# Routing stage of a two-layer mixture-of-experts trunk: a buffer of its own for every stored row tile of h and of x

## The edit

Each of the five row tiles of h, and each of x, gets a buffer of its own (most of them in the upper part of `work`, where four weight pieces land later). ScalarE no longer waits for an earlier store before it copies a tile. SyncE waits instead, before the first piece of each of the four places in `work`, for the stores of h and, in layer 1, for those of x. The three first stores of x count on one semaphore and the two last on another; ScalarE ends the stage after the first three.

```diff
--- before.py
+++ after.py
@@ -235,16 +235,16 @@
         rowof = list_b[:, 2 * NT * P:2 * NT * (P + 2 * NL)].rearrange("p (i t) -> p i t", i=2 * NT)
         logit_rows = work[:, D:D + P]
 
-        htok = [ys[0], ys[1]]
+        htok = [work[:, n:n + D] for n in (11264, 15360, 16384, 17408)] + [ys[0]]
         yl = [[work[:, (2 * j + k) * D:(2 * j + k + 1) * D] for k in range(2)] for j in range(NT)]
         ysum_c = [work[:, (2 * NT + b) * D:(2 * NT + b + 1) * D] for b in range(2)]
 
-        x_row = [work[:, D:2 * D], work[:, 4 * D + 3 * F:5 * D + 3 * F]]
+        x_row = [work[:, D:2 * D], work[:, 4 * D + 3 * F:5 * D + 3 * F], ys[1], work[:, 12288:12288 + D], work[:, 13312:13312 + D]]
         gate_row = work[0:NS + 1, 5 * D + 4 * F:6 * D + 4 * F]
         x_last = [ring[3][:, j * D:(j + 1) * D] for j in range(NPT)] + [ring[4][:, 0:D]]
         gate_last = [ring[4][:, D:2 * D]] * NPT + [ring[4][:, 2 * D:3 * D]]
         final_row = ring[4][:, 3 * D:4 * D]
-        assert at <= WORK and 2 * NT * (P + 2 * NL) <= 6 * F
+        assert at <= 11264 and 2 * NT * (P + 2 * NL) <= 6 * F and len(htok) == len(x_row) == NT
 
         at = 0
         e2, at = area(at, DC * T)
@@ -443,8 +443,12 @@
                         sp.wait_ge(rt[l]["turn"], 2 * NT)
                     else:
                         sp.wait_ge(rt[l]["list_ready"], 2)
+                        for b in range(2):
+                            sp.wait_ge(rt[l][f"rows_stored{b}"], 16 * ((NT + 1 - b) // 2))
                         if l == 0:
                             sp.wait_ge(mod_done, DEPTH * NBATCH)
+                        else:
+                            sp.wait_ge(x_rows_stored[1], 16 * (NT - 3))
                     load_piece(l, expert[p], 2 * part + h, piece[x], piece_loaded[x])
 
             def wait_last_use(l, x):
@@ -493,8 +497,8 @@
             load_moe(1)
             load_overflow(1)
 
-            for b in range(2):
-                sp.wait_ge(x_rows_stored[b], 16 * ((NT + 1 - b) // 2))
+            sp.wait_ge(x_rows_stored[0], 16 * 3)
+            sp.wait_ge(x_rows_stored[1], 16 * (NT - 3))
             sp.wait_ge(gate_row_stored, 16)
             for x in (6, 7):
                 wait_last_use(1, x)
@@ -1019,14 +1023,12 @@
                         act.wait_ge(r["lmax"], l + 1)
                         act.activation(ex, lg, ACT.Exp).then_inc(r["ex"], 1)
                     w = TW[j]
-                    if j >= 2:
-                        act.wait_ge(r[f"rows_stored{j % 2}"], 16 * (j // 2))
                     for half in range(2):
                         act.wait_ge(r["turn"], 2 * j + half + 1)
-                        ins = act.copy(htok[j % 2][0:w, half * HALF:(half + 1) * HALF], bank[half][0:w, :])
+                        ins = act.copy(htok[j][0:w, half * HALF:(half + 1) * HALF], bank[half][0:w, :])
                         ins.then_inc(r["turn_out"], 1)
                     act.wait_ge(r["turn_out"], 2 * j + 2)
-                    act.dma_start(h_rows[l][j * P:j * P + w, :], htok[j % 2][0:w, :]).then_inc(r[f"rows_stored{j % 2}"], 16)
+                    act.dma_start(h_rows[l][j * P:j * P + w, :], htok[j][0:w, :]).then_inc(r[f"rows_stored{j % 2}"], 16)
                 if l == 0:
                     mod_rows(4)
                     mod_rows(5)
@@ -1038,18 +1040,15 @@
                     act.dma_start(gate_rows, gate_row).then_inc(gate_row_stored, 16)
                     for j in range(NT):
                         w = TW[j]
-                        if j >= 2:
-                            act.wait_ge(x_rows_stored[j % 2], 16 * (j // 2))
                         for half in range(2):
                             act.wait_ge(r["turn"], 2 * NT + 2 * j + half + 1)
-                            act.copy(x_row[j % 2][0:w, half * HALF:(half + 1) * HALF], bank[half][0:w, :]
+                            act.copy(x_row[j][0:w, half * HALF:(half + 1) * HALF], bank[half][0:w, :]
                                      ).then_inc(r["turn_out"], 1)
                         act.wait_ge(r["turn_out"], 2 * NT + 2 * j + 2)
-                        act.dma_start(x_rows[j * P:j * P + w, :], x_row[j % 2][0:w, :]).then_inc(x_rows_stored[j % 2], 16)
+                        act.dma_start(x_rows[j * P:j * P + w, :], x_row[j][0:w, :]).then_inc(x_rows_stored[0 if j < 3 else 1], 16)
 
                     act.wait_ge(gate_row_stored, 16)
-                    for b in range(2):
-                        act.wait_ge(x_rows_stored[b], 16 * ((NT + 1 - b) // 2))
+                    act.wait_ge(x_rows_stored[0], 16 * 3)
                 stage_end(act, "act")
 
                 def xe_copy(q, b, n, used):
```

## What the kernel has to compute

```python
def moe(h, router_w, router_b, w_gate, w_up, w_down):
    t = h.reshape(-1, D)
    scores = jax.nn.softmax(t @ router_w, axis=-1)              # 16 experts
    # the best group of 4 experts, then the top 2 inside it, weights normalised -> gates (t, 16)
    hg = jnp.einsum('td,edf->tef', t, w_gate)                   # D 1024, F 512
    hu = jnp.einsum('td,edf->tef', t, w_up)
    hid = jax.nn.silu(hg) * hu * gates[..., None]
    return jnp.einsum('tef,efd->td', hid, w_down)

for i in range(2):                                              # DEPTH
    mod = silu(c) @ w_mod[i] + b_mod[i]                         # shifts, scales and gates
    x = x + g1 * mixer_i(modulate(x, ...))                      # layer 0: pooling, layer 1: RG-LRU
    h2 = modulate(x, norm_g[i, 1], sh2, sc2)
    x = x + g2 * moe(h2, router_w, router_b, moe_w_gate[i], moe_w_up[i], moe_w_down[i])
y = rmsnorm(x, final_g)
```

## Baseline

| | us |
|---|---|
| median of 3 executions | 1063.77 (1062.96 to 1064.09) |
| the profiled execution's own time | 1061.93 |
| its span in the profile | 1060.0 |
| TensorE matmul busy | 867.9 (82%) |
| VectorE / ScalarE / GpSimd busy | 299.1 / 196.9 / 77.2 |
| DMA, mean over the span | 311.31 MB, 294 GB/s |

### Profiler output for the unedited kernel

One profiled execution on the slowest core, in us unless ns is written; L12 is line 12 of the kernel. 1 busy time (PEld: TensorE's weight loads), 2 busy tenths in 40 slices (PEclk: granted clock), 3 DMA queues, 4 the chain that ended last, 5 costly groups with the idle time before them and its releaser, 6 DMA issues.

```text
span 1060.0 us, 14091 instructions
## 1 busy us (share of the span) xinstructions
PE 867.9 (82%) x5770; PEld 445.8 (42%) x5770; DVE 299.1 (28%) x663; ACT 196.9 (19%) x355; POOL 77.2 (7%) x147
## 2 busy tenths in 40 slices
PE   2778688999999997259999969964599999999810
PEld 0533334443333332248888758843244333333200
DVE  2594660101111000534320166155111100101018
ACT  1220411001000000241111661252110000100014
POOL 1000010000100000000000000000100000110014
PEclk9989688999999999569999989977599999999965
DMA  8999989999999996792000000017999989999972
GB/s 270 414 416 421 417 322 420 422 420 420 417 419 421 420 421 262 261 378 92 1 0 1 1 1 1 6 48 278 424 421 408 327 325 404 422 420 421 420 282 104
DMA packets 58834, 311.31 MB, mean 294 GB/s; under 512 B 8173, under 2 KB 11549, under 8 KB 28041
## 3 DMA queue, kind: packets, MB, share of 16 engines
q1 hardware_dynamic: 43088, 272.42, 63.4%
q10 hardware_dynamic: 9345, 20.14, 5.3%
q0 software_dynamic: 6336, 17.83, 4.3%
HBM read 294.68 MB, written 21.28 MB: 298 GB/s over the span
## 4 chain that ended last, share of the span: by engine, by line
PE 42%; DMA 6%; DVE 4%; ACT 3%; SPq 1%; issue 1%; ACTq 0%; POOLq 0%; PEldq 0%; POOL 0%; PEld 0%; DVEq 0%
PE banks L655 13%; PE banks L854 11%; PE banks L677 6%; PE banks L888 3%; PE banks L896 3%; PE banks L871 3%; DMA ring<-in_moe_w_down_dram 3%; DMA x_rows<-work 1%; PE banks L624 1%; DVE work L1402 1%; SPq L422 1%; ACT hT L970 1%; DMA work<-h_rows,toks 1%; DVE work L1392 1%; PE banks L578 1%
## 5 line engine op out<-in xcount | busy, mean ns | idle before, releaser
L655 PE MATMUL banks<-ring,work 128*32 128x512 f32 (+1 forms) x1280 | 240.3, 593 | 2.7 <-DMA hT<-in_moe_w_up_dram 2.7
L677 PE MATMUL banks<-ring,work 128*32 128x512 f32 (+1 forms) x992 | 157.1, 600 | 3.1 <-DMA ring<-in_moe_w_down_dram 3.1
L854 PE MATMUL banks<-hT,ring 128*128 128x272 f32 x512 | 120.3, 398 | 7.4 <-ACTq L366 6.6
L655 PEld LDWEIGHTS banks<-ring,work 128*32 128x32 f32 (+1 forms) x1280 | 72.3, 118 | 115.9 <-issue 113.4
L655 PE MATMUL banks<-work 128*32 128x512 f32 (+1 forms) x592 | 113.6, 594 | 1.7 <-DMA work<-in_moe_w_up_dram 1.7
L854 PEld LDWEIGHTS banks<-hT,ring 128*128 128x128 f32 x512 | 98.3, 193 | 29.2 <-ACTq L366 6.8
L655 PE MATMUL banks<-hT,work 128*32 128x512 f32 (+1 forms) x368 | 91.7, 611 | 1.7 <-DVE work L1528 1.7
L677 PEld LDWEIGHTS banks<-ring,work 128*32 128x32 f32 (+1 forms) x992 | 51.5, 119 | 93.8 <-issue 91.5
L1545 DVE COPY work<-banks 128x512 f32<-128x512 f32 x22 | 15.2, 692 | 218.9 <-PE banks L677 218.9
L542 PE MATMUL banks<-ring,work 128*32 128x512 f32 x384 | 49.5, 657 | 18.7 <-DMA ring<-in_w_mod_dram 18.5
L1537 DVE TENSOR_TENSOR work<-work,banks 128x512 f32<-128x512 f32 x22 | 15.1, 688 | 144.7 <-PE banks L655 144.7
(11 more groups left out here) (253 smaller groups left out, 852.5 us busy)
## 6 DMA issues: line engine op xcount, KB each, us to landing
ring<-in_moe_w_down_dram SPq DMA_DIRECT2D x58, 1024.0 KB, 23.2
ring<-in_w_mod_dram SPq DMA_DIRECT2D x48, 1024.0 KB, 24.6
ring<-in_moe_w_up_dram SPq DMA_DIRECT2D x40, 1024.0 KB, 15.9
ring<-in_moe_w_gate_dram SPq DMA_DIRECT2D x36, 1024.0 KB, 15.7
work<-in_moe_w_up_dram SPq DMA_DIRECT2D x18, 1024.0 KB, 22.9
hT<-in_moe_w_gate_dram SPq DMA_DIRECT2D x14, 1024.0 KB, 15.9
work<-in_moe_w_gate_dram SPq DMA_DIRECT2D x14, 1024.0 KB, 18.3
work<-y_rows ACTq DMA_DIRECT2D x16, 512.0 KB, 6.7
```

Source lines behind the costliest of these rows:

```text
L655: last = pe.matmul(bank[part][c0:c0 + cn, :], xe[b][:, k, c0:c0 + cn], w[:, kk, :], start=(k == 0), stop=(k == DC - 1))
L677: last = pe.matmul(bank[2 + half][c0:c0 + cn, :], hidT[b][:, k, c0:c0 + cn], w[:, kk, half * HALF:(half + 1) * HALF], start=(k == 0), stop ...
L854: last = pe.matmul(bank[2 * (i % 2) + h][:, 0:H2], w[:, k, :], hT[:, k, h * H2:(h + 1) * H2], start=(k == 0), stop=(k == DC - 1))
```

## On the chip

The edit saved 1.0% of the run time.

| | before | after |
|---|---|---|
| median, us | 1063.57 (4 runs, 1062.96 to 1064.09) | 1052.59 (4 runs, 1051.95 to 1053.47) |
| ratio | | 0.9898, 95% interval 0.988 to 0.9915 |
| profiled execution's own time, span | 1061.93, 1060.0 | 1052.16, 1050.3 |

The kernel became 11.0 us faster; 10.3 us had been forecast. The two profiled executions differ by 9.8 us. The granted TensorE clock averaged 0.907 in both, so it is not what made the difference. First the page after, in 40 slices of 26.3 us: TensorE, DMA share and rate.

A forecast was written before the change was run, and what follows sets the result against it. In routing, TensorE's turns wait for ScalarE to copy and store; the saturated weight stream ends the stage. Layer 1's 9.6 less 1 gives 8.6 us, plus layer 0's 1.7 makes 10.3: 1053.5 us, range 1050.5 to 1059.5.

The forecast's parts named there:

- the list starts 9.6 us earlier: Layer 1 routing: with free rows x's five turns end near 732.7 us, so the list starts at about 732.9, not 742.51.
- stores and gather, in flight together, give back 1 us: Layer 1 routing: x's stores now overlap the gather in the DMA engines; an estimated 1 us lost, leaving 8.6 us.
- the rival it named, stores that hold back the gather: Layer 1: stores and gather slow each other, gather no earlier, work pieces 2 us late; 1066 us, chance of slower 0.03.
- all of the gain arrives, though the weight stream ends the stage: Layer 1 experts: an earlier first tile frees weight places earlier, so all 8.6 us should arrive, being under 14.
- a reserve of 14 us: Layer 1 weight stream, 814 to 894 us: about 14 us lost at 348 instead of 421 GB/s to places not yet freed.
- layer 0 brings 1.7 us: Layer 0 routing: last turn waited 1.57 us for ScalarE's copy before the modulation matmuls that free places; about 1.7 us arrive.
- The waits added ahead of the four weight places: Layer 1 weight stream: added waits of the last four places lie behind fourteen queued pieces; the stream's start hardly moves.

## Looking back

### Why the prediction was right, and what it missed

**The main cause.** TensorE works in the order of its queue, and in layer 1 the ten short matmuls that complete the routing list (which token goes to which place of which expert tile) were queued behind the five turns of x. (A turn is TensorE's transpose of one row tile of x, which ScalarE then copies out of PSUM and stores.) The turns were held by ScalarE, which had two row buffers and waited for the store of the row tile two before, 8.23 us and then 2.62 us, while the weights kept the DMA engines full (423 GB/s from 732 to 740 us). The list was therefore 10 us late for no reason of its own (begun at 742.51 us with its input ready at 732.44), and the gather of the first rows and the first expert tile with it. Five buffers for x alone, with the stage ended after three of the stores, gave 9.7 of the 11 us (ratio 0.9909, interval 0.9889 to 0.9929). With two buffers for x put back and everything else of the change kept, the time was 1061.26 us against 1049.52 us for the whole change on the same chip. So the buffers are needed; how much more hangs on the stage's end stands below.

**The forecast that the list starts 9.6 us earlier: right in size, wrong in what releases it.** Counted from the first copy of a row of x, the list began after 16.81 us before and 6.84 us after, 9.97 us earlier. The forecast counted all five rows at 1.5 us each to about 732.7 us and let the list follow. That is where the last row's copy ends (732.09, in a stage that began 0.55 us earlier), but the list waits for the last turn only, which ended at 731.31. VectorE's work released the list, at 731.96. The two differ by under half a microsecond here. More speed in the turns brings nothing now.

**The forecast that stores and gather, in flight together, give back 1 us: right, measured 1.3.** The gather went from 8.84 to 10.14 us. The 1 us was a guess without a row behind it, so that it came so close is luck.

**The stage's end was not in the sum.** The forecast took for granted that after an early list the gather would still land last. It does (745.94 us), but only as the stage ends after three of x's five stores, and by a margin of 1.5 us: the third store, issued at 729.20, took 15.2 us, to 744.4. With ScalarE awaiting all five, the last one landed at 752.1 us, it released the first tile, and the kernel took 1057.01 us, 4.4 us more. So about a third to a half of the gain (3.7 of 10.9 us by the ratios, 4.7 of 8.9 in the stretch from the first copy of x to the first tile) hangs on that one line, which the prediction left out of its working; the rival it named, stores that hold back the gather, came to 1.3 us only.

**The forecast that all of the gain arrives, though the weight stream ends the stage: right.** TensorE's earlier start frees places earlier, and the stream fills the time it had lost waiting for them: 356 GB/s became 402 from 804 to 894 us, 13.9 us of loss became 4.1, and the last weights landed 9.9 us earlier. In eight profiles of seven kernels, with first expert tiles from 743.5 to 756.4 us, the time from that tile to the end stayed within 305.0 to 306.7 us. The forecast set a reserve of 14 us (what the stream had lost below its full rate) as the limit of what can arrive. That limit was not tested, as no run shifted the tile by more. About 4 us are left of it; by this estimate that is what a further shift could still bring.

**The forecast that layer 0 brings 1.7 us: right in size, loosely measured.** Five buffers for h alone gave 1.6 us with an interval of 0.2 to 2.9. In the profile the modulation matmuls, which free places for the stream, came 1.75 us earlier after the stage's begin; the forecast had read 1.57 us of wait there. It left out that these matmuls would also run sooner at the higher clock (0.98 against 0.50 from 139 to 142 us): the first 64 took 7.08 us instead of 9.03. The two parts measured one by one, 1.6 and 9.7 us, add up to 11.3, beside 10.9 us for the whole by its ratio.

**The waits added ahead of the four weight places cost nothing seen.** The last four places for weights, in the upper part of `work`, now also hold the new row buffers, so SyncE waits for the stores before it fills them. It waited 5.4 us, to about 750.8 us, for x's last stores, yet the DMA engines stayed at 422 to 428 GB/s through it: the two pieces issued just before took 31 to 33 us to land, so there was enough ahead.

What stays open: executions of one kernel differed by up to 5 us (1061.38 to 1066.7 us for the kernel before in one comparison), and the two medians of the whole change (1052.59 and 1049.52) by 3 us. In their two profiles 1.85 us of it were there at the logits' copy of layer 0, ahead of everything that the change touches; the cause is not known. With three buffers for x the median rose by 3.3 us where the profile's stretch rose by 5.7, but the profiled execution was the longest of four and was later by all of the shift.

### What to carry to other kernels

Look at what stands behind a store's wait on the queues of the other engines: here a wait for a by-product (rows for the last stage) held the copy that held the turn that held the list. Give such a by-product as many buffers as rows, and move its wait to the next use of the place; then find the next wait that expects the same stores, as the end of the stage did: left as it was, it would have cost about a third to a half of the gain here. Whether an earlier start helps a stage that a DMA stream ends is read from the stream's rate: add up what it lost below its full rate after the start, as an estimate of the most that it can return. Here 9.9 us arrived of 13.9.

### What the runs showed of the hardware

A store of 512 KB landed in 2.6 us (median, h of layer 1) while the DMA engines moved 120 GB/s (706 to 726 us). Beside the weight stream it took 8.0 to 11.9 us when at most two were in flight, and 9.7 to 17.8 us when they followed each other every 1.5 us. The fifth, of 128 KB, took 5.4 us in the kernel before and 18.6 us behind the four others. In the kernel before, the two stores issued at 726.80 and 728.29 us landed 3.7 us apart (736.45 and 740.16).

From this follows how much a number of buffers hides. With two buffers and a copy every 1.5 us, the third copy could start at 728.68, which is 1.9 us after the first store was issued at 726.80; with three it is 3.4 us. The first store took 9.7 us in the kernel before and 9.8 in the one with three buffers for x. That leaves 7.8 and 6.4 us to wait, and ScalarE's wait was longer than its usual one by 7.8 us (8.23 less 0.42) and 6.5 us (6.86 less 0.41).

The stores did not lower what the DMA engines moved in all: 421 GB/s from 732 to 740 us with up to five of them in flight, 423 in the kernel before with at most two. The weights' own rate, while the stores passed, is part of this sum and was not measured by itself.

The Trainium skill, page "DMA: Bandwidth & Descriptors", section "Queues, rings and completion order", states that each DMA engine takes packets in turn from the queues that have work. The trace agrees as far as it goes: in the kernel before, two weight pieces issued on SyncE's queue at 746.4 and 747.2 us took over 28 us to land, while the store of x issued on ScalarE's queue between them, at 746.70, landed in 5.4 us. So it did not wait behind the weights.
